# Expert sum of a two-block transformer: expert rows stationary for the last eight picks, with the fold of the first 24 moved in between

## What was changed

Picks 0 to 23 go as before, but the second half of a pick uses a 32-row part two further on. From pick 24 on, the v rows are stationary (eight 128 x 128 parts) and `weighted` moves (32 columns), so that the sum comes out as features by tokens in bank 3. The two banks of the first 24 picks are copied behind the gelu of pick 25 (ScalarE) and the dot of pick 26 (VectorE), and folded into bank 3 behind pick 27. Gelu and weights are made for groups of 4 up to pick 19, of 2 for picks 20 to 27, and singly for picks 28 to 31. The multiply with `final_norm` moves ahead of the wait for the norm's factor.

```diff
-PICK_STEP = 4
+PICK_GROUPS = [(j, 4) for j in range(0, PICKS - 12, 4)] + [(j, 2) for j in range(PICKS - 12, PICKS - 4, 2)] + [(j, 1) for j in range(PICKS - 4, PICKS)]
+WIDE_PICKS = PICKS - 8
+FOLD_BEHIND = WIDE_PICKS + 3
+GROUP_OF = {j + i: g for g, (j, n) in enumerate(PICK_GROUPS) for i in range(n)}
...
+        expert_sum = bank[3][:, 0:DC * OWN].rearrange("p (c n) -> p c n", n=OWN)
...
-            for j in range(0, PICKS, PICK_STEP):
-                act.wait_ge(s["dots_set"], j + PICK_STEP)
-                nc.scalar.activation(pick_w[:, j:j + PICK_STEP], dots[:, j:j + PICK_STEP], ACT.Gelu).then_inc(s["gelu_set"], 1)
+            for j, n in PICK_GROUPS:
+                act.wait_ge(s["dots_set"], j + n)
+                nc.scalar.activation(pick_w[:, j:j + n], dots[:, j:j + n], ACT.Gelu).then_inc(s["gelu_set"], 1)
+                if j + n == FOLD_BEHIND - 1:
+                    act.wait_ge(s["v_used"], WIDE_PICKS)
+                    nc.scalar.activation(acc_sb[:, 0:512], acc_banks[0][:, :], ACT.Copy).then_inc(s["acc_set"], 1)
...
             for j in range(PICKS):
-                if j % PICK_STEP == 0:
-                    pe.wait_ge(s["weighted_set"], j // PICK_STEP + 1)
+                pe.wait_ge(s["weighted_set"], GROUP_OF[j] + 1)
                 pe.wait_ge(rows_landed[j % ROW_SLOTS], 16 * (j // ROW_SLOTS + 1))
...
+                if j < WIDE_PICKS:
+                    for half in range(2):
+                        group = (j + half * GROUPS // 2) % GROUPS
...
+                for c in range(DC):
+                    ins = nc.tensor.matmul(expert_sum[:, c, :], rows_of(j)[:, D + c * P:D + (c + 1) * P], weighted[:, j, :],
+                                           start=(j == WIDE_PICKS and c == 0), stop=(j == PICKS - 1 and c == DC - 1))
                 ins.then_inc(s["v_used"], 1)
+                if j == FOLD_BEHIND:
+                    pe.wait_ge(s["acc_set"], 2)
+                    for c in range(DC):
+                        nc.tensor.matmul(expert_sum[:, c, :], cut_cols(acc_sb, c), cst2("same_token"), start=False, stop=False)
-            pe.wait_ge(s["acc_set"], 2)
-            fold(bank[3], acc_sb, range(DC)).then_inc(s["folded"], 1)
             sum_own(OWN)
...
+            def weigh(g):
+                j, n = PICK_GROUPS[g]
+                dve.wait_ge(s["gelu_set"], g + 1)
+                if n == 1:
+                    nc.vector.scalar_tensor_tensor(out=weighted[:, j, :], in0=cst2("same_token"), scalar=pick_w[:, j:j + 1],
+                                                   in1=gate[:, j:j + 1].broadcast_to([P, OWN]), op0=ALU.mult,
+                                                   op1=ALU.mult).then_inc(s["weighted_set"], 1)
+                    return
...
-                if j >= PICK_STEP and j % PICK_STEP == PICK_STEP // 2:
-                    weigh(j - PICK_STEP // 2 - PICK_STEP)
-            weigh(PICKS - PICK_STEP)
+                done = j + 1 if j >= WIDE_PICKS else j
+                while weighed[0] < len(PICK_GROUPS) and sum(PICK_GROUPS[weighed[0]]) <= done:
+                    weigh(weighed[0])
+                    weighed[0] += 1
+                if j == FOLD_BEHIND - 1:
+                    dve.wait_ge(s["v_used"], WIDE_PICKS)
+                    nc.vector.tensor_copy(acc_sb[:, 512:1024], acc_banks[1][:, :]).then_inc(s["acc_set"], 1)
             dve.wait_ge(s["v_used"], PICKS)
-            nc.vector.tensor_copy(acc_sb[:, 512:1024], acc_banks[1][:, :]).then_inc(s["acc_set"], 1)
-            dve.wait_ge(s["folded"], 1)
             add_gated(bank[3], gate_f)
             dve.wait_ge(s["own_resid_set"], 2)
             own_squares(own_resid, 1)
+            step(nc.vector.tensor_tensor(own_resid[:, :, :], own_resid[:, :, :], over_tokens(vcols("final"), DC), ALU.mult))
+            settle()
             dve.wait_ge(s["rstd_set"], 6)
-            step(nc.vector.tensor_tensor(result[:, :, :], own_resid[:, :, :], over_chunks(rstd[:, 0:OWN], DC), ALU.mult))
-            settle()
-            nc.vector.tensor_tensor(result[:, :, :], result[:, :, :], over_tokens(vcols("final"), DC), ALU.mult).then_inc(s["result_set"], 1)
+            nc.vector.tensor_tensor(result[:, :, :], own_resid[:, :, :], over_chunks(rstd[:, 0:OWN], DC), ALU.mult).then_inc(s["result_set"], 1)
```

More of the change, by code:

```diff
@@ L414, in build @@
         pick_w = put("pick_w", [P, PICKS])
+        own_add = put("own_add", [P, DC, OWN])
         acc_sb = put("acc_sb", [P, D])
-        own_add = put("own_add", [P, DC, OWN])
         result = put("result", [P, DC, OWN])
@@ L436, in build @@
             gate_shift_set gate_exp_set expert_set dots_set gelu_set weighted_set v_used
-            acc_set folded result_set out_stored vector_step scalar_step cond_landed
+            acc_set result_set out_stored vector_step scalar_step cond_landed
         """.split()
@@ L901, in _ @@
             nc.scalar.activation(gate[:, :], gate[:, :], ACT.Exp).then_inc(s["gate_exp_set"], 1)
-            for j in range(0, PICKS, PICK_STEP):
-                act.wait_ge(s["dots_set"], j + PICK_STEP)
-                nc.scalar.activation(pick_w[:, j:j + PICK_STEP], dots[:, j:j + PICK_STEP], ACT.Gelu).then_inc(s["gelu_set"], 1)
+            for j, n in PICK_GROUPS:
[4 more added lines that the diff above has]
+                    nc.scalar.activation(acc_sb[:, 0:512], acc_banks[0][:, :], ACT.Copy).then_inc(s["acc_set"], 1)
             log_exp_tables()
-            act.wait_ge(s["v_used"], PICKS)
-            nc.scalar.activation(acc_sb[:, 0:512], acc_banks[0][:, :], ACT.Copy).then_inc(s["acc_set"], 1)
             factors(own_features)
@@ L1338, in _ @@
             for j in range(PICKS):
-                if j % PICK_STEP == 0:
-                    pe.wait_ge(s["weighted_set"], j // PICK_STEP + 1)
+                pe.wait_ge(s["weighted_set"], GROUP_OF[j] + 1)
                 pe.wait_ge(rows_landed[j % ROW_SLOTS], 16 * (j // ROW_SLOTS + 1))
[L1342 to L1345, removed]
+                if j < WIDE_PICKS:
+                    for half in range(2):
+                        group = (j + half * GROUPS // 2) % GROUPS
+                        rows = slice(group * OWN, (group + 1) * OWN)
+                        ins = nc.tensor.matmul(acc_banks[half][rows, :], weighted[:, j, :], rows_of(j)[:, D + 512 * half:D + 512 * (half + 1)],
+                                               start=(j < GROUPS), stop=(j >= WIDE_PICKS - GROUPS))
+                    ins.then_inc(s["v_used"], 1)
+                    continue
+                for c in range(DC):
+                    ins = nc.tensor.matmul(expert_sum[:, c, :], rows_of(j)[:, D + c * P:D + (c + 1) * P], weighted[:, j, :],
+                                           start=(j == WIDE_PICKS and c == 0), stop=(j == PICKS - 1 and c == DC - 1))
                 ins.then_inc(s["v_used"], 1)
-            pe.wait_ge(s["acc_set"], 2)
-            fold(bank[3], acc_sb, range(DC)).then_inc(s["folded"], 1)
+                if j == FOLD_BEHIND:
+                    pe.wait_ge(s["acc_set"], 2)
+                    for c in range(DC):
+                        nc.tensor.matmul(expert_sum[:, c, :], cut_cols(acc_sb, c), cst2("same_token"), start=False, stop=False)
             sum_own(OWN)
@@ L1851, in _ @@
                                          gate_sum[:, :].unsqueeze(2).broadcast_to([P, G_HEADS, TOPK]), ALU.mult))
-            def weigh(j):
-                picks = slice(j, j + PICK_STEP)
-                dve.wait_ge(s["gelu_set"], j // PICK_STEP + 1)
+            def weigh(g):
[6 more added lines that the diff above has]
+                    return
+                picks = slice(j, j + n)
                 step(nc.vector.tensor_tensor(pick_w[:, picks], pick_w[:, picks], gate[:, picks], ALU.mult))
                 settle()
-                shape = [P, PICK_STEP, OWN]
+                shape = [P, n, OWN]
                 nc.vector.tensor_tensor(weighted[:, picks, :], cst2("same_token").unsqueeze(1).broadcast_to(shape),
                                         pick_w[:, picks].unsqueeze(2).broadcast_to(shape), ALU.mult).then_inc(s["weighted_set"], 1)
+            settle()
             dve.wait_ge(s["token_x_set"], 2)
+            weighed = [0]
             for j in range(PICKS):
```

## What the kernel has to compute

```python
def block(xb):
    ...
    g = jax.nn.softmax(best_s, axis=-1)
    u = expert_u[idx]
    act = jax.nn.gelu(jnp.einsum('cd,chkd->chk', xb, u).astype(jnp.float32), approximate=False)
    w = (g * act).astype(xb.dtype)
    return jnp.einsum('chk,chkd->cd', w, expert_v[idx])
```

## Baseline

| | before |
|---|---|
| time, median of 3 runs | 544.71 us (543.18 to 559.82) |
| profiled execution, its own time | 542.01 us |
| its span, slowest of 8 cores | 539.3 us (the others from 534.0) |
| PE / DVE / ACT / POOL busy | 80% / 62% / 37% / 14% |
| HBM read | 133.87 MB, 249 GB/s over the span |
| matmul records of L1344, the picks' products | 128, 20.7 + 14.2 us busy |
| last two VectorE operations (L1880, L1882) | 0.43 us each, at 536.27 and 536.73 us |

### Its profile

The page is one execution under the profiler, slowest core; times in us unless marked ns, Lnnn a source line. Parts: engine busy times, 40 slices in busy tenths (PEclk is TensorE's granted clock), DMA queues, the critical chain, the costliest instruction groups (busy, mean ns, idle before and its releaser), DMA issues.

```text
span 539.3 us, 7635 instructions; the slowest of 8 cores (534.0 to 539.3 us)
## 1 busy us (share of the span) xinstructions
PE 432.8 (80%) x2990; PEld 342.4 (63%) x2990; DVE 336.3 (62%) x701; ACT 198.6 (37%) x393; POOL 78.0 (14%) x115
## 2 busy tenths in 40 slices
PE   6799998899999999999999999997988402222335
PEld 2579986667799999999999998786634200000002
DVE  0777778772779787877878755743533993443442
ACT  1853226974574435344353443643412110000001
POOL 2400110000301111101110000400000633333100
PEclk9699999999999999999999999998988655656656
DMA  8999979000999999999997554699431699999970
GB/s 215 341 225 307 323 227 325 12 2 15 275 320 337 347 302 350 336 328 327 331 306 248 191 167 140 204 315 344 161 110 47 205 330 345 341 343 339 346 241 10
DMA packets 32883, 134.51 MB, mean 249 GB/s; under 512 B 3952, under 2 KB 4336, under 8 KB 28496
## 3 DMA queue, kind: packets, MB, share of 16 engines
q0 software_dynamic: 14704, 71.63, 40.8%
q1 hardware_dynamic: 18000, 62.35, 35.5%
q10 hardware_dynamic: 144, 0.06, 0.1%
HBM read 133.87 MB, written 0.16 MB: 249 GB/s over the span
## 4 chain that ended last, share of the span: by engine, by line
PE 68%; DMA 16%; DVE 6%; ACT 4%; issue 3%; POOL 2%; POOLq 0%; DVEq 0%; ACTq 0%
PE psum L1091 15%; PE psum L962 12%; PE psum L964 11%; PE psum L963 11%; DMA front_rows<-experts,expert 7%; DMA back_rows<-experts,expert 5%; PE psum L1176 3%; PE psum L1344 3%; DMA line_consts<-const 2%; PE psum L1063 2%; DMA ring<-weights 2%; PE psum L1049 2%; PE psum L1182 1%; PE psum L1122 1%; POOL front_rows L608 1%
## 5 line engine op out<-in xcount | busy, mean ns | idle before, releaser
L962 PE MATMUL psum<-x_high,w_high 128*128 128x256 f32 (+1 forms) x528 | 151.9, 288 | 6.4 <-DVE x_low L1409 3.4
L964 PE MATMUL psum<-x_high,ring_low 128*128 128x256 f32 (+1 forms) x528 | 150.0, 284 | 0.0
L963 PE MATMUL psum<-x_low,w_high 128*128 128x256 f32 (+1 forms) x528 | 149.7, 284 | 0.0
L1372 DVE TENSOR_TENSOR ring_low<-ring,w_high 128x1024 fp32r<-128x1024 f32 x96 | 116.6, 1220 | 15.8 <-ACT w_high L656 15.8
L962 PEld LDWEIGHTS psum<-x_high,w_high 128*128 128x128 f32 x528 | 100.6, 191 | 11.7 <-issue 10.2
L656 ACT ACTIVATE w_high<-ring 128x1024 fp32r<-128x1024 f32 x96 | 98.4, 1052 | 19.3 <-DMA ring<-weights 13.8
L963 PEld LDWEIGHTS psum<-x_low,w_high 128*128 128x128 f32 x528 | 100.8, 191 | 1.0 <-issue 0.2
L964 PEld LDWEIGHTS psum<-x_high,ring_low 128*128 128x128 f32 x528 | 100.7, 191 | 0.0
L1344 PE MATMUL psum<-front_rows,weighted 128*32 128x512 f32 x80 | 20.7, 1010 | 50.4 <-DVE weighted L1860 50.4
L795 ACT ACTIVATE silu_sb<-psum 128x256 f32<-128x256 f32 x22 | 8.5, 387 | 98.2 <-PE psum L964 98.2
L1344 PEld LDWEIGHTS psum<-front_rows,weighted 128*32 128x32 f32 x80 | 3.9, 159 | 63.3 <-DVE weighted L1860 56.5
(11 more groups left out here) (282 smaller groups left out, 619.2 us busy)
## 6 DMA issues: line engine op xcount, KB each, us to landing
ring<-weights SPq DMA_DIRECT2D x110, 512.0 KB, 10.8
ada_later<-w_ada POOLq DMA_DIRECT2D x36, 512.0 KB, 9.5
ada_slots<-w_ada POOLq DMA_DIRECT2D x12, 512.0 KB, 9.1
late<-weights POOLq DMA_DIRECT2D x12, 512.0 KB, 14.1
ring<-weights_q SPq DMA_DIRECT2D x8, 384.0 KB, 3.0
bias<-bias_line POOLq DMA_DIRECT2D x3, 512.0 KB, 11.9
small_sb<-small POOLq DMA_DIRECT2D x1, 1536.0 KB, 15.4
x_in<-x_t SPq DMA_DIRECT2D x4, 272.0 KB, 9.7
```

The source lines that it names most:

```text
L962: nc.tensor.matmul(b[:, 0:n], cut_cols(high, c), xh, start=(c == 0), stop=False)
L963: nc.tensor.matmul(b[:, 0:n], cut_cols(high, c), xl, start=False, stop=False)
L964: ins = nc.tensor.matmul(b[:, 0:n], cut_cols(low, c), xh, start=False, stop=(c == DC - 1))
L1372: nc.vector.tensor_tensor(ring_low[:, u % RING, :], ring[:, u % RING, :], w_high[:, n % HIGHS, :].bitcast(F32), ALU.subtract).then_inc(s[" ...
```

## Timing with the edit

Slower: a run takes 1.3% more time than it did.

| | before | after |
|---|---|---|
| time, median | 544.67 us (543.18 to 559.82, 4 runs) | 551.46 us (550.22 to 552.68, 4 runs) |
| ratio after to before | | 1.0132, 95% interval 1.0106 to 1.0159 |
| profiled execution, its own time | 542.01 us | 552.41 us |
| its span, slowest core | 539.3 us (core 5) | 550.6 us (core 1) |
| spans of the 8 cores, mean | 537.1 us | 545.7 us |

The kernel got slower by 1.3%, 7.2 us by the ratio. Some executions of every kernel here run in a slower state of the chip (559.82 us is one), and the ratios leave them out. It leaves out when a core began to gather, which differs by some us from core to core in both kernels.

The account below looks back on a forecast made before the run. The prediction took the kernel, where the change acts, to be bound by the gather of the expert rows. Its terms, 544.7 - 4.9 - 0.4 - 0.3 + 1.0, gave about 540.1 us, range 537.2 to 543.2.

Parts of the forecast that it names:

- The gather bounds the stage, so slots that come free earlier give little: In the gather of expert rows: DMA 0.98 busy, a pick lands every 3 us; slots freed earlier gain 0.3 us.
- Behind the last landing only one pick is left, worth 4.9 us: After the last dot: only pick 31's products, 2.10 us, remain; end at 528.1, 4.9 us sooner, if TensorE has nothing else.
- The clock rises after some us of steady work, and picks then cost 2.1 to 3 us: On TensorE from pick 24: low clock for picks 24 and 25, then, if it rises, 2.1 to 3 us each.
- A pick costs about 3 us at the low clock: Picks with stationary rows: about 3 us each at first, from a fold record of 403 ns against 276.
- Picks 26 and 27, the fold and picks 28 to 30 at 2.1 to 3 us each are done between 526 and 528 us: TensorE's work ahead of pick 31: done between 526 and 528 us if the clock rises, pick 31 between 528 and 530.
- 1 us of the gain: TensorE keeping up with the gather: about 1 us of the 5.3 us best case expected lost.
- One multiply leaves the tail, 0.4 us: At the kernel's end: one of the last two multiplies leaves the tail, saving 0.4 us.
- The way to the other side: the clock stays low, nine groups of 3.9 us, 554 us: TensorE from 507.8: nine groups end at 543, 10 us later than the old fold; 554 us, no chance of its own.

## Review

### Why the prediction was wrong

The kernel was forecast at 540.1 us, 4.6 us faster. It took 551.46 us, against 544.67 before: ratio 1.0132 (1.0106 to 1.0159). The main cause: the eight last picks and the fold (the eight products that sum the row parts of the other picks and turn them) became nine groups of products with a new 128 x 128 stationary operand for every 32 moving columns, at 3.45 us a group, on a TensorE whose granted clock stayed at 0.50. On the slowest core they ran without rest from 513.7 to 544.6 us, 31 us of work, while the last weights were ready at 531.0. Over the eight cores the time from the last dot's start to the product with the gate, called the gap here, went from 7.96 to 14.80 us.

Point by point:

- **The gather bounds the stage, so slots that come free earlier give little.** Right in kind; it gave nothing. The last gather was issued 27.7 us ahead of its dot in place of 20.9, but from first to last dot it took 86.9 us on the slowest core after and 86.5 before (means of the eight cores 87.1 and 85.5).
- **Behind the last landing only one pick is left, worth 4.9 us.** The path was read rightly, but its condition, that TensorE had nothing else left, failed: four picks were left.
- **The clock rises after some us of steady work, and picks then cost 2.1 to 3 us.** This is the step that failed. It was taken from the burst of wide products before, during which the clock did come up (its mean of 0.57 there is 5.6 us at 0.50 and the last 1 us at 1.00). The kernel before held a sign against it that was misread: the 403 ns record of the old fold was taken for its first, at a clock still low, but it was its last, at 532.6 us; the clock was 1.00 when the fold began, the first record took 297 ns, and the clock fell while the narrow products ran. In the kernel after, the clock stayed at 0.50 on all eight cores through about 31 us of work with stationary rows. With four wide products of ones added ahead of the first such pick, two picks on one core took 3.8 us at a clock of 0.94, the next two 7.0 us at 0.50, and it stayed there through the last 18.5 us of work without a rest. On another core of that run the clock fell within pick 25, with TensorE at work without a break from 6.6 us before the fall. With wide products added between as well, one core kept its clock at 1.00 and a pick took 1.86 us and the gap 6.9 us; the seven others of the same execution ended at 0.50 (four were there all along, one lost the clock after 6.6 us), with 3.46 us a pick at that clock and gaps of 22.7 to 27.6 us. That is the direct proof that the clock, not the form alone, sets what a pick costs.
- **A pick costs about 3 us at the low clock.** Mis-sized: 3.45 us. The estimate took the factor 1.46 from one record's length, 403 to 276 ns; the spacing between records is what counts, and it goes from about 116 to 123 ns at full clock to 215, a factor near 1.8. From the start at 513.71 us, nine groups of 3 us would have ended at 540.7 on the slowest core, a gap of 11.5 us, and of 3.45 us at the 544.6 measured, a gap of 15.45; at 2.1 us the last weights would have set the end, with a gap near 3.9 (estimates from these rows). So of the 11.6 us between 3.9 and 15.5 the low clock makes 7.6 and the size of the pick 4.
- **Picks 26 and 27, the fold and picks 28 to 30 at 2.1 to 3 us each are done between 526 and 528 us.** This sum is wrong. Six groups from 513.7 us end between 526.3 and 531.7, and with pick 31 at 3 us the end is 534.7, 1.7 us later than the old fold's. At its own upper price the plan was a loss already, where only 1 us of the gain was written off.
- **One multiply leaves the tail, 0.4 us.** Right: from the product with the gate to the last multiply's end 4.17 to 3.77 us on the slowest cores, 4.10 to 3.77 by the mean of the eight.
- **The way to the other side: the clock stays low, nine groups of 3.9 us, 554 us.** It is what happened, at 3.45 us a group: with that price the same sum ends at 538.9, 5.9 us later than the old fold, and gives about 550 us. The 554 us of this rival is 1.7% slower, and no chance was set on it; the range ended at 543.2 us, below it.

The number of stationary picks sets the loss. With four in place of eight the kernel took 1.0050 of the time before, with the gap at 10.1 us. With none, and everything else of the change kept, it took 0.9969 (0.9954 to 0.9985): the rest of the change is a gain of 0.3%, and the stationary rows cost about 1.6%, 8.9 us, on top of it (6.6 us of it in the mean gap, 14.80 against 8.18).

Busy share was the wrong guide to the clock. In the burst before, PE was busy 6.44 of 6.7 us and its weight loads 1.45, and the clock rose; in the stretch after, PE was busy 30.89 of 30.9 us and its loads 30.80, and it did not. The Trainium skill, in "TensorE: Matmul & The Clock Gate", section "What's actually happening", says that the clock follows how busy the PE has lately been and that activity releases the throttle; by the busy share of the records this trace disagrees. The same skill, in "Trainium Kernel Development and Optimization", section "Performance Expectations", calls matmul busy time a bad metric for how close a kernel is to roofline and names MFU and the busy share of LDWEIGHTS as the good ones. That is said of roofline and not of the clock; here PE's busy share hardly differs between the two stretches (96% and 100%) and that of the loads does (22% and 100%).

What stays open: what exactly the clock needs of a mixed stretch. With one wide product per stationary pick it held on one core of eight, and with four stationary picks on two of eight to the end; no run tells what set those cores apart. Short rests do not: one core that rested for 0.4 of 4 us kept the clock, and one that had worked for 6 us without a rest lost it. Whether the many loads or the few moving columns let the clock go is open too. Not tried: stationary rows in a narrower type, and products made for two picks at once.

### What to carry to other kernels

Before turning a product so that the large operand is stationary and few columns move, price it at the low clock, by the spacing of such records and not by the length of one, and do not count on steady work of that form to raise the clock. Here it cost 3.45 us against 0.9 us for the same pick with 512 columns moving in four groups side by side. Then compare that price with the interval at which the input lands, 3.1 us a pick here, and count every extra group, such as the fold, and every wait for a group of weights: what is left over piles up behind the last landing, four picks here. A wide burst ahead of a short chain of narrow products can be worth keeping: the old fold, behind a burst of 32 wide records, took 2.1 us, and behind one pick's wide products 3.6. Look up in a trace which record of a group is the long one before a price is taken from it.

### What the runs showed of the hardware

- Products of 128 x 128 stationary and 32 moving columns ran back to back for 31 us, PE and loads both busy all the time, at a granted clock of 0.50 on all eight cores.
- The clock also went down under them where it was up: 0.70 to 0.94 in the first 4 us on six cores, 0.50 in every window after, on one of them with TensorE busy 4.00 of 4.00 us; with a longer wide stretch ahead, 0.82 to 1.00 at first on all eight, and 0.50 from 8 us on.
- One wide product behind each such pick never raised the clock: 0.50 through 28 us of unbroken work.
- The same group of 16 records took 1.86 us at a clock of 1.00 and 3.46 us at 0.50.
- The cores of one execution can part ways on the clock with the same program: spans of 537.0 and 562.3 us in one run, the first with the clock at 1.00 in the tail and the second at 0.50.
